# Heads stage of a retention and mixture-of-experts kernel: order of token tiles in the value projection, and the matmul form of the modulation sums

## What was changed

In the first chunk of the value slice the context tiles (4 and 5) are multiplied ahead of the latent ones. For the modulation sums ScalarE rounds the weighed row `macc` to `mh`, VectorE subtracts to get `ml`, and TensorE multiplies both by two columns of ones in `fp32r`, accumulating in two PSUM rows. `mh` and `ml` share memory with the attention tiles `ah` and `al`. The memory of `macc` is no longer released by the sum but by the in-order subtraction on VectorE.

```diff
@@ -375,7 +375,8 @@
         og = sb("og", [P, NX, DV])
         bst, mv, pad = sb("bst", [P, NX, 6]), sb("mv", [P, NX, 4]), sb("pad", [1, 1])
         macc, mbias, mout = sb("macc", [P, 2, H]), sb("mbias", [P, H]), sb("mout", [1, H])
-        ones, zero = sb("ones", [P, 1]), sb("zero", [P, D // 8])
+        ones_r = sb("ones_r", [P, 2], F32R)
+        ones, zero = sb("ones", [P, 2]), sb("zero", [P, D // 8])
         pj, pS = banks("pj", NTOK), banks("pS", 2)
         raw_in = [sem(f"raw_in{i}") for i in range(RING)]
         rope_in, strip_in, gn_in, set_ok = sem("rope_in"), sem("strip_in"), sem("gn_in"), sem("constants_set")
@@ -388,7 +389,8 @@
         normed, gated, dv, zero_out = sem("o_normed"), sem("gated"), sem("dve_steps"), sem("zero_out")
         bias_in, m_first, m_sum, m_row, m_out = (sem(n) for n in ("mod_bias_in", "mod_first", "mod_summed", "mod_row", "mod_out"))
         row_free, pool_pad = sem("mod_row_free"), sb("pool_pad", [1, 1])
-        m_acc, m_step = sem("mod_accumulated"), sem("mod_steps")
+        m_acc, m_step, m_hi, m_lo = (sem(n) for n in ("mod_accumulated", "mod_steps", "mod_hi", "mod_lo"))
+        mh, ml = ah, al
         g_out = [sem(f"gated_out{i}") for i in range(NX)]
         w1 = a["ret_w_in"].rearrange("o (k p) n -> p (o k) n", p=P)
         wm = [a["w_mod"][lay].rearrange("(k p) n -> p k n", p=P) for lay in range(2)]
@@ -472,8 +474,9 @@
 
                         if v >= 2:
                             pe.wait_ge(m_row, h * MH + v - 1)
-                        pe.wait_ge(m_acc, h * MH + v + 1)
-                        pe.matmul(pS[v % 2][0:1, :], ones[:], macc[:, v % 2], start=True, stop=True).then_inc(m_sum, 1)
+                        pe.wait_ge(m_lo, h * MH + v + 1)
+                        pe.matmul(pS[v % 2][0:2, :], ones_r[:], mh[:, v % 2], start=True, stop=False)
+                        pe.matmul(pS[v % 2][0:2, :], ones_r[:], ml[:, v % 2], start=False, stop=True).then_inc(m_sum, 1)
 
                     for c in range(NCH):
                         s, cc = c // CPS, c % CPS
@@ -482,7 +485,8 @@
                             pe.wait_ge(consumed, h * NIT + c + 1)
                         else:
                             pe.wait_ge(consumed, h * NIT + RING + at_item["w", c, 0] + 1)
-                        for t in range(NX if s == 2 else NTOK):
+                        tiles = [NX, NX + 1] + list(range(NX)) if s == 1 and cc == 0 else range(NX if s == 2 else NTOK)
+                        for t in tiles:
                             if cc == 0:
 
                                 if s == 0 and t < NX:
@@ -562,9 +566,17 @@
                 act.preload_act_table(ACT.Silu)
                 for s in g_out:
                     act.nop().then_inc(s, 1)
+                act.wait_ge(set_ok, 1)
+                act.activation(ones_r[:], ones[:], ACT.Copy)
                 for c in range(CPS):
                     split_hi(act, 0, c)
                 with act.Fori(0, HEADS) as h:
+
+                    def mod_hi(v):
+                        act.wait_ge(m_acc, h * MH + v + 1)
+                        if v >= 2:
+                            act.wait_ge(m_sum, h * MH + v - 1)
+                        act.activation(mh[:, v % 2], macc[:, v % 2], ACT.Copy).then_inc(m_hi, 1)
 
                     def qkT_hi(t):
                         act.wait_ge(qkt, h * NTOK + t + 1)
@@ -583,11 +595,15 @@
 
                     for c in (4, 5, 6):
                         split_hi(act, h, c)
+                        if c < 6:
+                            mod_hi(c - 4)
                     for t in range(NX, NTOK):
                         act.wait_ge(proj, h * NSL + t + 1)
                         act.activation(kc[:, t - NX], pj[t][:, DK:H], ACT.Copy).then_inc(kc_read, 1)
                     for c in (7, 8, 9, 10):
                         split_hi(act, h, c)
+                        if c < 10:
+                            mod_hi(c - 5)
                     for t in range(NTOK):
                         act.wait_ge(proj, h * NSL + NTOK + t + 1)
                         act.activation(vh[:, t], pj[t][:, :], ACT.Copy).then_inc(v_hi, 1)
@@ -634,7 +650,7 @@
                         pool.dma_start(scr["mod"][lay, 0:1, bass.ds(col, H)], mout[:]).then_inc(m_out, 16)
                         pool.wait_ge(m_out, h * (16 * MH) + 16 * v + 16)
 
-                        pool.tensor_tensor(pool_pad[:], ones[0:1, :], ones[0:1, :], ALU.mult).then_inc(row_free, 1)
+                        pool.tensor_tensor(pool_pad[:], ones[0:1, 0:1], ones[0:1, 0:1], ALU.mult).then_inc(row_free, 1)
 
                     store_mod(0)
                     for t in range(NX):
@@ -690,9 +706,7 @@
                             if k % 2 == 0:
                                 dve.wait_ge(raw_in[slot], h * (16 * per_turn[slot]) + 16 * arrivals[it])
                             if k == 0:
-
-                                if v >= 2:
-                                    dve.wait_ge(m_sum, h * MH + v - 1)
+                                pass
                             elif k == 1:
                                 dve.wait_ge(m_first, h * MH + v + 1)
                             elif k % 2:
@@ -713,6 +727,10 @@
                         dve.wait_ge(m_acc, h * MH + v + 1)
                         dve.memset(pad[:], 0.0).then_inc(consumed, 1)
 
+                    def mod_lo(v):
+                        dve.wait_ge(m_hi, h * MH + v + 1)
+                        dve.tensor_tensor(ml[:, v % 2], macc[:, v % 2], f(mh[:, v % 2]), ALU.subtract).then_inc(m_lo, 1)
+
                     def row_mod(v):
                         dve.wait_ge(m_sum, h * MH + v + 1)
 
@@ -752,8 +770,10 @@
 
                     weigh_mod(0)
                     split_lo(h, 4)
+                    mod_lo(0)
                     weigh_mod(1)
                     split_lo(h, 5)
+                    mod_lo(1)
                     row_mod(0)
                     split_lo(h, 6)
                     for t in range(NX):
@@ -762,11 +782,14 @@
                     weigh_mod(2)
                     row_mod(1)
                     split_lo(h, 8)
+                    mod_lo(2)
                     weigh_mod(3)
                     row_mod(2)
                     split_lo(h, 9)
+                    mod_lo(3)
                     weigh_mod(4)
                     split_lo(h, 10)
+                    mod_lo(4)
                     row_mod(3)
                     for t in range(NTOK):
                         dve.wait_ge(v_hi, h * NTOK + t + 1)
```

## What the kernel has to compute

```python
# per layer i; c is one row of 1024, w_mod[i] is 1024 x 6144
mx = jnp.split(jax.nn.silu(c) @ w_mod[i] + b_mod[i], 6, axis=-1)
# layer 0: hx has 512 latent tokens, hc 256 context tokens, w_in is 1024 x 6144
qx, kx, vx, gx = jnp.split(hx @ w_in, [D, 2 * D, 4 * D], axis=-1)
kc, vc         = jnp.split(hc @ w_in[:, D:4 * D], [D], axis=-1)
qx, kx = rope(qx), rope(kx)               # latent tokens only
o = bidirectional_retention(qx, kx, vx, states from kc, vc)     # 4 heads
yx = (groupnorm(o) * silu(gx)) @ w_out
```

## Baseline

| | before |
|---|---|
| median of 3 runs | 2108.09 us |
| profiled execution, its own time | 2110.89 us |
| its span | 2109.2 us |
| TensorE matmul busy | 1882.3 us (89%) |
| VectorE busy | 1523.9 us (72%) |
| ScalarE busy | 1101.5 us (52%) |
| mean granted TensorE clock | 0.939 of full |

### Its profile

One profiled execution on the slowest core, in us unless ns is written; L12 is line 12 of the kernel. 1 busy time (PEld: TensorE's weight loads), 2 busy tenths in 40 slices (PEclk: granted clock), 3 DMA queues, 4 the chain that ended last, 5 costly groups with the idle time before them and its releaser, 6 DMA issues. The chain is left out here.

```text
span 2109.2 us, 26397 instructions
## 1 busy us (share of the span) xinstructions
PE 1882.3 (89%) x8526; PEld 1528.6 (72%) x8526; DVE 1523.9 (72%) x1469; ACT 1101.5 (52%) x1048; POOL 176.5 (8%) x215
## 2 busy tenths in 40 slices
PE   6699999999789469999999999687499999999992
PEld 1478777787678458888888888576388888888882
DVE  4774857667333468888888988644598989898985
ACT  4322131222231167777777776432477777777772
POOL 0012223132300100000000000200100000000002
PEclk9699999999989589999999999787799999999996
DMA  9374665666362389999999996422699999999994
GB/s 360 103 247 120 227 185 169 211 195 217 100 259 62 145 317 393 393 397 384 402 386 403 380 401 279 170 82 100 268 386 403 384 405 382 401 385 398 390 367 159
DMA packets 138687, 601.92 MB, mean 285 GB/s; under 512 B 15711, under 2 KB 28167, under 8 KB 88348
## 3 DMA queue, kind: packets, MB, share of 16 engines
q1 hardware_dynamic: 114506, 518.08, 63.0%
q10 hardware_dynamic: 13540, 46.16, 5.6%
q0 software_dynamic: 10608, 37.28, 5.5%
HBM read 548.47 MB, written 52.99 MB: 285 GB/s over the span
## 5 line engine op out<-in xcount | busy, mean ns | idle before, releaser
L1373 DVE TENSOR_TENSOR moe_wl<-raw,moe_wh 128x2048 fp32r<-128x2048 f32 x388 | 871.5, 2288 | 123.5 <-ACT moe_wh L1313 120.6
L1313 ACT ACTIVATE moe_wh<-raw 128x2048 fp32r<-128x2048 f32 x388 | 718.0, 1910 | 44.6 <-PE moe_pg L326 22.7
L324 PE MATMUL heads_pj<-heads_wh,hTh 128*128 128x512 f32 (+1 forms) x512 | 197.9, 387 | 16.6 <-DVE heads_rt L733 9.8
L324 PE MATMUL moe_pg<-moe_wh,moe_xh 128*128 128x512 f32 x528 | 209.0, 396 | 1.9 <-DVE moe_xl L1379 1.9
L326 PE MATMUL moe_pg<-moe_wh,moe_xl 128*128 128x512 f32 x528 | 206.7, 391 | 0.0
L325 PE MATMUL moe_pg<-moe_wl,moe_xh 128*128 128x512 f32 x528 | 205.4, 389 | 0.0
L324 PE MATMUL moe_pu<-moe_wh,moe_xh 128*128 128x512 f32 x512 | 202.6, 396 | 0.0
L324 PE MATMUL moe_pd<-moe_wh,moe_hh 128*128 128x512 f32 x512 | 202.6, 396 | 0.0
L326 PE MATMUL moe_pd<-moe_wh,moe_hl 128*128 128x512 f32 x512 | 200.1, 391 | 0.0
L326 PE MATMUL moe_pu<-moe_wh,moe_xl 128*128 128x512 f32 x512 | 199.7, 390 | 0.0
L325 PE MATMUL moe_pu<-moe_wl,moe_xh 128*128 128x512 f32 x512 | 199.1, 389 | 0.0
(11 more groups left out here) (282 smaller groups left out, 2787.1 us busy)
## 6 DMA issues: line engine op xcount, KB each, us to landing
raw<-in_moe_w_gate_dram SPq DMA_DIRECT2D x132, 1024.0 KB, 7.4
raw<-in_moe_w_up_dram SPq DMA_DIRECT2D x128, 1024.0 KB, 7.1
raw<-in_moe_w_down_dram SPq DMA_DIRECT2D x128, 1024.0 KB, 9.8
head_raw<-in_w_mod_dram SPq DMA_DIRECT2D x80, 512.0 KB, 4.6
moe_xb<-xs_scr ACTq DMA_DIRECT2D x36, 512.0 KB, 8.9
ys_scr<-moe_yb ACTq DMA_DIRECT2D x34, 512.0 KB, 8.3
head_raw<-in_ret_w_in_dram SPq DMA_DIRECT2D x32, 512.0 KB, 5.2
xs_scr<-heads_zero POOLq DMA_DIRECT2D x25, 512.0 KB, 7.2
```

The costliest lines, as they stand in the source:

```text
L324: pe.matmul(out, lhs[0], rhs[0], start=start, stop=False)
L1313: act.activation(wh[:, c % RING:c % RING + 2], raw[:, c % RAW:c % RAW + 2], ACT.Copy).then_inc(hi, 1)
L1373: dve.tensor_tensor(wl[:, c % RING:c % RING + 2], raw[:, c % RAW:c % RAW + 2], f(wh[:, c % RING:c % RING + 2]), ALU.subtract).then_inc(lo, 1)
```

## Forecast, written ahead of the run

TensorE's and VectorE's chains were taken to run at nearly one pace, with the gate projection's last wait on VectorE. Chain growth of 4.2 us a head, 16.8 over four, plus 1 us for the clock gave 2126 us, range 2112 to 2138.

## Timing with the edit

Run time went up by 0.77%.

The changed kernel takes 2126.68 us (median of 6 runs, 2122.08 to 2127.46) where the kernel before takes 2108.64 on the same chip (6 runs). The ratio on record, which goes by all runs, is 1.0077, 95% interval 1.0067 to 1.0088: 0.8% slower. (The two medians alone give 1.0086.)

A forecast was written before the change was run, and what follows sets the result against it.

The forecast's parts named there:

- Which chain bounds the stage: Heads stage: TensorE and VectorE chains run at nearly one pace; the last wait before the gate projection is on VectorE.
- The rotation wait: TensorE's wait for rotation reads: 2.3 us in each head, most of it hidden by multiplying context tiles first.
- What comes off TensorE: Row sums on TensorE: about 0.5 us saved each, 10 us in twenty; with context tiles first up to 17 us.
- The order on ScalarE: ScalarE's row copy stands before the next weight split, delaying it and VectorE's half by about 0.9 us.
- the failed step: Waits for transfers absorb some of the added vector-chain work but not most, leaving 4.2 us a head.
- the three terms: Chain growth per head: 0.6 + 0.6 us before the rotation, 0.9 + 0.6 at the third row, about 1.5 at the last.
- the 1.2 us ahead of the rotation: Chain growth before the rotation in each head, counted as 0.6 + 0.6 us.
- the other mis-sized term: TensorE clock: stalls of 8 us may cost a little more by the clock, estimated at 1 us.
- the chain's term: Copies and subtractions lengthen the chain to the gate projection by 4.2 us a head, 16.8 us over four heads.

## Afterwards

### Why the prediction came out as it did

The change made the kernel slower by 18 us (2126.68 against 2108.64 us, ratio 1.0077). The main cause: in every head the weighed modulation rows now pass over ScalarE and VectorE before TensorE may sum them, and this work stands in the queues ahead of the weight and value splits that release the gate projection. It acts twice, and the two terms are of like size. TensorE, now early, idles 3.1 to 3.6 us ahead of the fifth sum of each head and comes out of it at half clock, which costs 1.4 to 2.9 us a head (8.0 us in all, 5.2 in a second profile of the same kernel). And the gate comes 1.4, 1.7 and 2.7 us later in heads two to four and 0.3 earlier in the first (5.5 us in all, 5.9 in the second profile). The other 3.4 of the 16.9 us that the heads end later in the profile are lost ahead of the stage, in code that the change leaves as it was: the transposes there begin at 66.53 us instead of 63.10. In the second profile it is 2.2 us. Whether the change causes any of it is not shown.

- **Which chain bounds the stage.** The prediction said that TensorE's chain and VectorE's run at nearly one pace, so that work taken off TensorE would turn into waiting. That held. With the order of tiles alone changed, the waits for the rotation (9.8 us) left the list of waits, 9.3 us of waits for the fifth row and the value split came, the gates came only 2.0 us earlier, and the kernel took 2113.07 us against 2110.34. The rotation wait was put at 2.3 us in each head; that is the longest single wait. There are two in each of the last three heads, 2.9 to 3.8 us a head, and none in the first.
- **What comes off TensorE.** Half a microsecond a sum: right. A sum held TensorE from 111.89 to 112.84 us, 0.95, and now from 114.25 to 114.72, 0.47. The 1.4 us that the prediction also named for a sum, up to the next projection, had a wait for the value split in it. The Trainium skill, "FP8 and Floating Point Precision", section "TensorE Precision Notes", says that true FP32 takes four passes through the array. The trace fits that: 0.95 us is about four times the 0.23 us between two rounded matmuls of the same 512 columns.
- **The order on ScalarE.** The prediction said that the rounding ahead of the next weight split holds that split, and VectorE behind it, for about 0.9 us. The trace shows VectorE's waits for it in the third head going from none to 0.85 us behind the third row, from none to 0.86 behind the fourth and from 0.76 to 1.53 behind the fifth. With the roundings of rows three to five put behind the split, the gates were 0.5 us earlier over four heads than in the kernel before, not 5.5 later, in the profiled execution (both without what is late ahead of the stage). The median, 2120.74 us, is 6 us below the change's, but its interval (1.0039 to 1.0075) overlaps the one of the change (1.0067 to 1.0088). The mechanism is shown in the trace, its worth in the median only roughly.
- **What is absorbed: the failed step.** The prediction added 1.2, 1.5 and 1.5 us to a chain of 4.2 us a head and said that most of it is not absorbed in waits. Measured it was 1.4, 1.7 and 2.7 us in heads two to four and -0.3 in the first, 5.5 in all instead of 16.8. Two of the three terms had their size: in the third head the way from the third row's end to the fourth's grew by 1.4 us (10.37 against 9.01), and the one from the fifth row's end to the value split by 1.4 (3.93 against 2.56). What failed is the 1.2 us ahead of the rotation, and the statement that most is not absorbed. The rotation began only 0.2 us later; the third row ended 0.6 us earlier in the head than before, because the wait for GpSimd inside the rotation shrank from 1.89 to 1.25 us and one for the transfer from 0.53 to 0.35; and the fourth row's delay, 0.86 us of wait and a 0.6 us subtraction which the sum did not count, vanished in the wait for the first piece of the fifth row, which went from 3.59 to 1.67 us. In the first head 2.2 us more were absorbed at the gate itself: before, it came 2.95 us after the start of the value split, now 0.72.
- **The clock: the other mis-sized term.** The prediction gave it 1 us in all, for stalls of 8 us. It is 8.0, and the stalls ahead of the sums are 23.6 us, 13.3 of them ahead of the fifth sums: at half clock a part of the 24 matmuls of the next chunk is run, and the chunk takes 7.05 to 8.48 us instead of 5.6. With 14 matmuls put into the wait and nothing else changed, the kernel took 2117.98 us, 8.7 less (ratio 1.0037 instead of 1.0077), and the clock stayed at 1.00. The Trainium skill, "TensorE: Matmul & The Clock Gate", section "Wait — 56ns, not 53.3ns?", gives 426.7 ns from start to start for 512 columns on the cold array and 215.7 on the warm one. The trace agrees for the first (408.99 to 409.42, 0.43 us); in this mix with weight loads the second is 0.23.

So the predicted 2126 us stands beside a measured 2126.68 because errors cancelled: 11 us too much for the chain, 7 too little for the clock, and 3.4 us ahead of the stage that no term stood for. The direction and the mechanism of the chain's term were right, its size was three times too large; the closeness was luck. What stays open: why the stage ahead of the heads runs late; why the kernel with the roundings behind the split and ten matmuls in the wait, both together, still took 2118.66 us in the median, where its best run took 2114.63; and why the split sums without the reorder took 2127.45, with the transfer for the fifth row landing later.

### What to carry to other kernels

Where two engines run at nearly one pace, work moved from one to the other is paid on the second and turns into a wait on the first; look at which instruction of which queue the new one is put in front of, and put it behind whatever was ready earlier. An idle gap made on TensorE is not free even if another engine's chain sets the end: price the matmuls behind it at half clock, from the rows, and count the gap as a term of its own. A sum that comes out right should still be checked part by part; cutting each turn of the loop at two fixed events, and marking one more ahead of the loop so that the first turn is not charged with what was late before it, was enough here to find the errors.

### What the runs showed of the hardware

Extra matmuls whose result is thrown away made the kernel faster: 56 of them, 13 us of TensorE time in the 3 to 4 us gaps, took 8.7 us off. The clock also fell behind shorter waits than the 3.1 to 3.6 us of the change: in the kernel with the order of tiles alone, behind waits of 0.82 and 2.26 us in the second head and of 0.94 and 2.26 in the third, with one sum between the two, but not in the fourth, where they were 0.71 and 2.27; and in the kernel with the roundings behind the split and ten matmuls in the wait once, behind waits of 1.31 and 0.56 us, but not in the heads beside it with 1.18 and 1.15. In the changed kernel it stayed at full speed behind six single waits of 1.53 to 2.00 us ahead of third and fourth sums. How long a stretch at half clock lasts varies as well: the first gate chunks of the four heads lost 8.0 us to it in the profile of the change, and 5.1 us in that of its repetition.
